# Norms applied as a per-partition scale and shift on turned tokens, tile by tile

### What is the reference?

```python
def rmsnorm(x, g):
    y = x * lax.rsqrt(jnp.mean(x * x, axis=-1, keepdims=True) + EPS)
    return y * g
def modulate(xn, shift, scale):
    return xn * (1.0 + scale) + shift
def adaln(cvec, w_ada, b_ada):              # six rows of 1024 per layer and kind of token
    return split(silu(cvec) @ w_ada + b_ada, 6)

for l in range(2):
    sh1, sc1, g1, sh2, sc2, g2 = adaln(cvec, w_ada[l], b_ada[l])
    h = modulate(rmsnorm(y, attn_norm[l]), sh1, sc1)
    y = y + g1 * (concat(attention, retention)(h @ w_in[l]) @ w_out[l])
    h = modulate(rmsnorm(y, ffn_norm[l]), sh2, sc2)
    y = y + g2 * (swiglu(h) if l == 0 else experts(h, top2(h @ w_router)))
```

### What was edited?

- Each tile is only multiplied by its root on ScalarE (scaled) and turned by TensorE (turn). Scale and shift are then applied on VectorE to the turned tile, where they are one number per partition: eight tensor_scalar operations of 128x128 a tile (feature). The high copy and the low subtraction read that result from SBUF.
- The modulation rows and norm weights are turned too (turn_rows, turned_rows); the spread of the first rows over the partitions is dropped, and of the spread rows of the other norms only those of the expert norm stay. There GpSimd makes the token-major tokens (token_major).
- The first pieces of each input projection and the second half of each output projection go tile by tile. The router's logits are made token-major, one tile at a time.
- Two x tiles are loaded ahead of the last chunk of the first modulation unit.
- The layer-1 input norm's last residual addition moves from VectorE to GpSimd. The splits of the first expert's third and fourth unit move behind the first gather selection.
- Of the 16 modulation chunks of layer 1's projection and retention, 8 remain; the other 8 stand in its attention.

```diff
-        ada_extra = [0] + [1] * (NC - 2) + [0]
-        ADA_RET = 2 * DK - sum(ada_extra)
-        assert ADA_RET == NT + 1
+        ada_extra = [[0] + [1] * (NC - 2) + [0], [0, 1, 0, 0, 1, 0, 0, 1, 0, 0, 1, 0, 0, 0]]
+        ADA_RET = NT + 1
+        assert [sum(q) for q in ada_extra] == [2 * DK - ADA_RET, DK - ADA_RET]
...
             for k in range(DK - ADA_RET, DK):
-                add_ada(l, 2, k)
-            if l == 0:
-                for k in range(DK):
-                    add_ada(1, 0, k)
+                add_ada(l, 2 - l, k)
+            for k in range(DK):
+                add_ada(1, 2 * l, k)
...
-                for q in chunks[:DK]:
+                for i, w in enumerate((attn_norm, ffn_norm)):
+                    sp.dma_start(nwraw[2 * DK * i:2 * DK * (i + 1), :], w.rearrange("l (k p) -> (l k) p", p=P)).then_inc(c_loaded, 16)
+                for q in chunks[:DK - 1]:
                     load(q, slot(q))
                 sp.dma_start(x[:, 0, :], x_prompt[0]).then_inc(x_loaded, 16)
-                sp.dma_start(x[:, 1:3, :], x_sample[0].rearrange("(t p) d -> p t d", p=P)).then_inc(x_rest, 16)
+                sp.dma_start(x[:, 1, :], x_sample[0, 0:P, :]).then_inc(x_loaded, 16)
+                load(chunks[DK - 1], slot(chunks[DK - 1]))
                 load(chunks[DK], slot(chunks[DK]))
+                sp.dma_start(x[:, 2, :], x_sample[0, P:2 * P, :]).then_inc(x_last, 16)
...
+                    def token_major(t):
+
+                        h = moe["htok"][:, t, :]
+                        pool.wait_ge(xr_made, NT * 3 + t + 1)
+                        pool.wait_ge(hT_psum, NT * 3 + t + 1)
+                        pool.wait_ge(scale_made, 1)
+                        link(g.tensor_tensor(h, h, modsb[:, KIND[t], 1, :], ALU.mult))
+                        g.tensor_tensor(h, h, modsb[:, KIND[t], 0, :], ALU.add).then_inc(htok_made, 1)
+
+                    if l == 0:
+                        norm_rstd(1)
+                    else:
+                        norm_rstd(3, (0, 1))
+                        token_major(0)
+                        norm_rstd(3, (2,))
+                        token_major(1)
+                        token_major(2)
...
+                        norm_rstd(2, (0, 1))
+                        pool.wait_ge(gated_made, 1)
+                        g.tensor_tensor(x[:, 2, :], x[:, 2, :], ffn["htok"][:, 0, :], ALU.add).then_inc(x2_made, 1)
+                        norm_rstd(2, (2,))
...
+                def scaled(n, m, t):
+
+                    act.wait_ge(rstd_made, NT * n + t + 1)
+                    s.activation(m["htok"][:, t, :], x[:, t, :], ACT.Copy, scale=pstat[:, t:t + 1]).then_inc(xr_made, 1)
+
+                def high(n, m, t, halves=(0, 1)):
+
+                    for b in halves:
+                        act.wait_ge(hT_f_made, 2 * NT * n + 2 * t + b + 1)
+                        s.activation(m["hTh"][:, 4 * b:4 * b + 4, P * t:P * (t + 1)], features(m, t, b),
+                                     ACT.Copy).then_inc(hT_hi_made, 1)
...
+                for t in range(2):
+                    square(0, mix[0], t, (x_loaded, 32))
+                    scaled(0, mix[0], t)
+                split_to(IN[0, 0]["m"])
+                high(0, mix[0], 0)
+                square(0, mix[0], 2, (x_last, 16))
                 split_to(IN[0, 0]["m"] + 1)
+                scaled(0, mix[0], 2)
+                high(0, mix[0], 1)
+                high(0, mix[0], 2)
...
-                        act.wait_ge(wr_loaded, 16)
-                        s.activation(moe["wrh"][:], moe["wr"][:], ACT.Copy).then_inc(wr_hi, 1)
                         for n in range(2):
                             expert_hi(act, s, 0, n)
-                        act.wait_ge(lgT_psum, 1)
-                        s.activation(moe["lgT"][:], psum[0][0:8, 0:TOK], ACT.Copy).then_inc(lgT_made, 1)
+                        token_high(1)
                         act.wait_ge(route_made, 1)
                         s.activation(moe["r"][:, 1, :, 0:1], moe["r"][:, 1, :, 0:1], ACT.Exp).then_inc(lg_exp, 1)
+                        token_high(2)
                         for n in range(2, AHEAD):
                             expert_hi(act, s, 0, n)
                         barrier(pool_too=True)
...
+                def turned_rows(u):
+
+                    l, k = divmod(u, ADA_UNITS)
+                    dve.wait_ge(modT_psum, u + 1)
+                    src = psum[MODT_BANK[u]][:].rearrange("p (c j q) -> p q j c", c=4, j=4)[:, 0:2]
+                    n = 2 * l + (k > 0)
+                    shift, scale = (modT[:, n, i].rearrange("p q (j c) -> p q j c", j=2) for i in range(2))
+                    if k < 2:
+                        last = v.tensor_copy(shift, src[:, :, 2 * k:2 * k + 2, :])
+                    if k != 1:
+                        w = nwT[:, n % 2, l, :].rearrange("p (j c) -> p j c", j=2)
+                        for q in range(2):
+                            last = v.scalar_tensor_tensor(out=scale[:, q], in0=src[:, q, 2 - k:4 - k, :], scalar=1.0, in1=w,
+                                                          op0=ALU.add, op1=ALU.mult)
+                    last.then_inc(modT_made, 1)
+                    dve.wait_ge(modT_made, u + 1)
+
+                def feature(n, m, t):
+
+                    dve.wait_ge(hT_psum, NT * n + t + 1)
+                    q = KIND[t]
+                    for b in range(2):
+                        for c_ in range(4):
+                            kt = 4 * b + c_
+                            last = v.tensor_scalar(features(m, t, b)[:, c_, :], psum[2 * t + b][:, P * c_:P * (c_ + 1)],
+                                                   modT[:, n, 1, q, kt:kt + 1], modT[:, n, 0, q, kt:kt + 1], ALU.mult, ALU.add)
+                        last.then_inc(hT_f_made, 1)
+
+                def low(n, m, t):
+
+                    for b in range(2):
+                        dve.wait_ge(hT_hi_made, 2 * NT * n + 2 * t + b + 1)
+                        c, ts = slice(4 * b, 4 * b + 4), slice(P * t, P * (t + 1))
+                        v.tensor_tensor(m["hTl"][:, c, ts], features(m, t, b), m["hTh"][:, c, ts].bitcast(f32),
+                                        ALU.subtract).then_inc(hT_made, 1)
+
+                def token_low(t):
+
+                    dve.wait_ge(hth_made, t + 1)
+                    v.tensor_tensor(moe["htl"][:, t, :], moe["htok"][:, t, :], moe["hth"][:, t, :].bitcast(f32), ALU.subtract)
+
+                make_modrow(0)
+                turned_rows(0)
+                feature(0, mix[0], 0)
+                split_to(IN[0, 0]["m"])
+                low(0, mix[0], 0)
+                split_to(IN[0, 0]["m"] + 1)
+                for t in (1, 2):
+                    feature(0, mix[0], t)
+                    low(0, mix[0], t)
...
                                                       in1=nw[:], op0=ALU.add, op1=ALU.mult)
-                    link(last)
-
-                def first_scale(kind):
-
-                    for hf in range(2):
-                        dve.wait_ge(spread_psum, 4 * kind + hf + 1)
-                        cs = slice(512 * hf, 512 * (hf + 1))
-                        last = v.scalar_tensor_tensor(out=modsb[:, kind, 1, cs], in0=psum[SPREAD_BANK[4 * kind + hf]][:], scalar=1.0,
-                                                      in1=nw[:, cs], op0=ALU.add, op1=ALU.mult)
-                    link(last)
...
-                def norm(n, m, between=None, after0=None):
-                    def scale(t):
-                        h = m["htok"][:, t, :]
-                        if n == 0 and t < 2:
-                            first_scale(KIND[t])
-                        dve.wait_ge(rstd_made, NT * n + t + 1)
-                        link(v.scalar_tensor_tensor(out=h, in0=x[:, t, :], scalar=pstat[:, t:t + 1],
-                                                    in1=modsb[:, KIND[t], 1, :], op0=ALU.mult, op1=ALU.mult))
-                        if n == 0:
-                            dve.wait_ge(shift_made, 4 if t else 2)
-                        v.tensor_tensor(h, h, modsb[:, KIND[t], 0, :], ALU.add).then_inc(htok_made, 1)
...
-                    def low(t):
-                        if n == 3:
-                            dve.wait_ge(hth_made, t + 1)
-                            v.tensor_tensor(moe["htl"][:, t, :], m["htok"][:, t, :], moe["hth"][:, t, :].bitcast(f32),
-                                            ALU.subtract)
...
-                    scale(0)
-                    if after0:
-                        after0()
-                    scale(1)
-                    low(0)
-                    scale(2)
-                    if between:
-                        between()
-                    low(1)
-                    low(2)
-
-                make_modrow(0)
-                dve.wait_ge(mod_loaded, 16)
+                    last.then_inc(scale_made, 1)
...
-                                dve.wait_ge(x1_made, 6 * l + n - 1)
```

(180 more changed lines are left out.)

256 lines of the change are left out of this document (131 added, 125 removed).

### What did one profiled run look like?

The page is one execution under the profiler, slowest core; times in us unless marked ns, Lnnn a source line. Parts: engine busy times, 40 slices in busy tenths (PEclk is TensorE's granted clock), DMA queues, the critical chain, the costliest instruction groups (busy, mean ns, idle before and its releaser), DMA issues.

```text
span 1376.8 us, 18410 instructions
## 1 busy us (share of the span) xinstructions
PE 1278.1 (93%) x6706; PEld 1062.3 (77%) x6707; DVE 844.1 (61%) x934; ACT 649.3 (47%) x818; POOL 211.9 (15%) x288
## 2 busy tenths in 40 slices
PE   6899988998999999989998898999999999999994
PEld 3677675778999999977666777788888888888872
DVE  0633565673342433463356676788888888987988
ACT  1433334432332322324233543477877877776771
POOL 1212922121000000021094212000000000000044
PEclk9999999999999999999999999999999999999998
DMA  9566664759443252336566043589989989889991
GB/s 343 206 234 241 224 191 154 216 161 370 169 151 124 94 180 92 100 114 249 184 232 206 29 126 97 205 314 367 333 327 365 336 329 362 334 331 344 340 373 46
DMA packets 99946, 316.43 MB, mean 230 GB/s; under 512 B 7552, under 2 KB 36448, under 8 KB 93744
## 3 DMA queue, kind: packets, MB, share of 16 engines
q1 hardware_dynamic: 89808, 280.73, 55.9%
q0 software_dynamic: 10080, 34.92, 7.9%
HBM read 298.28 MB, written 17.34 MB: 229 GB/s over the span
## 4 chain that ended last, share of the span: by engine, by line
PE 74%; DVE 11%; DMA 7%; issue 3%; ACT 3%; POOL 0%; PEld 0%; PEldq 0%; SPq 0%; ACTq 0%; DVEq 0%; POOLq 0%
PE bank L1705 15%; PE bank L1707 14%; PE bank L1706 14%; PE bank L698 6%; PE bank L681 4%; PE bank L683 4%; PE bank L682 4%; DMA raw<-in_w_in 4%; PE bank L1723 3%; DVE wlo L1371 2%; PE bank L752 2%; DMA raw<-in_w_ada 2%; PE bank L1879 2%; ACT whi L1151 1%; PE bank L1890 1%
## 5 line engine op out<-in xcount | busy, mean ns | idle before, releaser
L402 DVE TENSOR_TENSOR wlo<-raw,whi 128x1408 fp32r<-128x1408 f32 (+1 forms) x126 | 176.8, 1430 | 43.2 <-ACT whi L397 42.9
L402 DVE TENSOR_TENSOR wlo<-rawx,whi 128x1408 fp32r<-128x1408 f32 (+2 forms) x126 | 181.6, 1479 | 18.0 <-ACT whi L397 17.9
L397 ACT ACTIVATE whi<-raw 128x1408 fp32r<-128x1408 f32 (+1 forms) x126 | 150.7, 1215 | 70.1 <-PE bank L1707 69.9
L1371 DVE TENSOR_TENSOR wlo<-raw,whi 128x2048 fp32r<-128x2048 f32 (+3 forms) x42 | 87.8, 2094 | 139.0 <-ACT whi L1151 138.9
L1705 PE MATMUL bank<-whi,xeh 128*128 128x512 f32 (+1 forms) x432 | 163.5, 378 | 1.6 <-DVE wlo L402 1.3
L397 ACT ACTIVATE whi<-rawx 128x1408 fp32r<-128x1408 f32 (+2 forms) x126 | 150.9, 1214 | 29.8 <-PE bank L1707 28.9
L1707 PE MATMUL bank<-whi,xel 128*128 128x512 f32 (+1 forms) x432 | 162.1, 375 | 0.0
L1706 PE MATMUL bank<-wlo,xeh 128*128 128x512 f32 (+1 forms) x432 | 160.4, 371 | 0.0
L1151 ACT ACTIVATE whi<-raw 128x2048 fp32r<-128x2048 f32 (+3 forms) x42 | 72.3, 1722 | 172.6 <-DMA raw<-in_w_in 136.0
L1705 PE MATMUL bank<-whi,hTh 128*128 128x512 f32 (+2 forms) x336 | 126.6, 377 | 10.6 <-DVE wlo L1371 8.9
L1706 PE MATMUL bank<-wlo,hTh 128*128 128x512 f32 (+2 forms) x336 | 123.2, 367 | 0.0
(11 more groups left out here) (316 smaller groups left out, 2436.5 us busy)
## 6 DMA issues: line engine op xcount, KB each, us to landing
raw<-in_w_ada SPq DMA_DIRECT2D x48, 1024.0 KB, 6.7
raw<-in_w_exp_gate SPq DMA_DIRECT2D x36, 704.0 KB, 5.9
raw<-in_w_exp_up SPq DMA_DIRECT2D x36, 704.0 KB, 5.8
rawx<-in_w_exp_gate SPq DMA_DIRECT2D x36, 704.0 KB, 6.4
rawx<-in_w_exp_up SPq DMA_DIRECT2D x36, 704.0 KB, 6.7
raw<-in_w_exp_down SPq DMA_DIRECT2D x45, 512.0 KB, 5.5
rawx<-in_w_exp_down SPq DMA_DIRECT2D x45, 512.0 KB, 5.8
raw<-in_w_in SPq DMA_DIRECT2D x16, 1024.0 KB, 5.2
```

The lines of the kernel that those rows point to most:

```text
L397: s.activation(expert_split(wflat[0], n), expert_raw(n), ACT.Copy).then_inc(unit_hi, 1)
L402: v.tensor_tensor(expert_split(wflat[1], n), expert_raw(n), expert_split(wflat[0], n).bitcast(f32), ALU.subtract).then_inc(unit_lo, 1)
L1371: v.tensor_tensor(wlo[:, q["m"] % RING, 0:z], raw[:, q["n"] % RING, 0:z], whi[:, q["m"] % RING, 0:z].bitcast(f32), ALU.subtract).then_inc( ...
```

### What were the times without the change?

| | |
|---|---|
| median of the runs | 1384.18 us |
| the profiled execution | 1378.4 us, span 1376.8 us |
| busy share of the span | TensorE 93%, VectorE 61%, ScalarE 47%, GpSimd 15% |
| 33 to 52 us, first norm | TensorE busy 15.35 of 19 us, granted clock 0.85 |
| 278 to 315 us, layer 0 output projection and dense norm | TensorE 31.60 of 37, VectorE 32.29 |
| 578 to 607 us, layer 1 first norm | TensorE 24.49 of 29, VectorE 27.01, clock 0.94 |
| 607 to 720 us, layer 1 projection | TensorE 107.78 of 113, clock 1.00 |
| 843 to 877 us, expert norm and routing | TensorE 26.74 of 34, VectorE 29.93, clock 0.90 |
| 877 to 1376 us, experts | TensorE 468.61 of 499, DMA share 0.86 |

### What was expected?

Bound: the exposed TensorE-to-VectorE chain of each of four norms. 6 + 3.5 + 4.5 + 4 + 1 - 1.5 = 17.5 us, taken as 14.5 since chains may catch on one another: 1369.7 us, range 1361 to 1380.

### Did it help?

Slower: a run takes 0.58% more time than it did.

The changed kernel takes 1390.08 us (median of 20 runs) against 1382.67 us before (20 runs): a ratio of 1.0058, 95% interval 1.0041 to 1.0075. It is slower by some 7 to 8 us, where 14.5 us less was forecast. Its profiled execution took 1386.03 us with a span of 1384.4 us, 7.6 us longer than the span of before; it is one of the quicker of the 20 (1385.30 to 1396.28).

The account below looks back on a forecast made before the run.

Parts of the forecast that it names:

- Expert norm: Expert part's first gather selection, at 875.83 us before, 4 us sooner: router works per tile, GpSimd's about 20 us nearly fills the gap.
- The added turns of modulation rows: Five added turns of modulation rows cost about 2.5 us of TensorE, half of it already counted in the norms.
- The eight chunks: Chunks cost 8.3 us of TensorE wherever they stand: layer-1 projection gives that back, layer-1 attention pays it.
- 1 us for fewer waits: Layer-1 projection and attention: plus 1 us gained for fewer waits once the chunks are moved.
- First norm: Start: first two token tiles turned before the modulation arrives; first projection pieces end about 53 us, not 58.91, 6 us sooner.
- The 1 MB of x: Start: x loaded ahead of the last modulation chunk, a price of 3 us at 339 GB/s.
- Dense norm: Open stretch before the dense part, 300.4 to 315.06 us, loses 3.5 us, with tile 0 and part of tile 1 done earlier.
- Layer-1 norm: Layer-1 input norm, first pieces ending at 613.65 us before, loses 4.5 us as the last residual addition moves to GpSimd.
- The strongest way to the slower side: Late expert-norm scale rows, GpSimd ending after the router add 10 us; moved chunks cost 8 unreturned: 1388 us; slower chance 0.07.

### Why was the prediction wrong?

The change made the kernel slower by 0.58% because three costs that the forecast priced at little or nothing outweighed its gains: the expert norm, a new wait in layer 0's projection, and a lower matmul rate from tiles at other addresses. Four edits took most of this away: GpSimd's token-major operations cut from 1024 columns to 8, tile 2's turn put ahead of tile 1's router matmuls, the early turn of modulation rows put behind the projection, the tiles put 4,096 bytes above their old places. The kernel then took 1370.01 us against 1379.78 before: 0.63% faster. That shows the cause and is no time to be had, since the narrow operations leave the experts' tokens without scale and shift in 1016 columns. The stage times below are from one profiled execution of each kernel; the changed kernel's took 1386.03 us, its median is 1390.08.

- **Expert norm: 4 us sooner forecast, 11.1 us later measured. This is the largest miss.** From the first matmul of layer 1's output projection to the first gather, 64.86 us became 75.99, and 80.4 and 79.3 in two kernels that differ from the changed one only elsewhere (the rows' turn behind layer 0's projection, the tiles' places). GpSimd's two operations a tile were seen as a load on GpSimd alone and even counted too long (3.3 us each; they took 2.35 and 2.78). What failed is that their cost to VectorE beside them was put at nothing: its subtraction, whose operands now both lie in SBUF, took 2.1 us instead of 0.68. Cut to 8 columns, the GpSimd operations let it go at 0.685 us with the same operands, and the kernel's ratio fell from 1.0058 to 1.0005. The Trainium skill, "SBUF — State Buffer", section "Who interferes with whom", says that a VectorE instruction with two SBUF inputs contends with a GpSimd instruction that reads SBUF; the trace agrees, 2108 ns beside it and 685 ns without.
- **The order in the same norm was not in the forecast.** TensorE idled 5.76 us for tile 1's low part while tile 2's turn, ready since 847.6 us, stood behind it until 857.25, and the router then ran at 1.2 GHz (5.1 us for a tile's 24 matmuls, 2.7 at 2.4 GHz). With the turn put ahead alone the ratio fell from 1.0058 to 1.0020. VectorE's token-wide scale rows took another 2.35 us ahead of a residual, and TensorE waited 3.1 us for tile 0's scaled tokens before the last tile's pieces of the output projection. No run took the scale rows away; with the turn ahead and GpSimd narrow the stretch of 64.86 us before was still 68.1. Its end also hangs on TensorE's clock: the last batch of idle_work, which the first gather selection waits for, took 2.70 us at 2.4 GHz in the changed kernel and 5.04 at 1.2 GHz in the two kernels with 80.4 and 79.3 us.
- **Layer 0's projection: no change forecast, 5.4 us more measured.** The added turns of modulation rows were priced as 2.5 us of TensorE (the sum took 1.5 us for the half of it that is not in the norms). One of them stands in the middle of the projection and needs a row that VectorE makes in a list behind GpSimd's roots: TensorE waited 4.1 us and continued at the lower clock. With that turn behind the projection the stage took 111.63 us instead of 116.93 (111.51 before). The kernel's ratio fell by 0.0031, to an interval (1.0002 to 1.0051) that overlaps the changed kernel's, so what the whole gains is less sure than the stage.
- **Matmul rate: not in the forecast at all.** The new small tiles push every phase tile 1,408 bytes up, and the expert tiles stand in another order. The kernel before with nothing but these places moved took 25.27 instead of 24.87 us per dense turn and 52.52 instead of 52.00 us per expert on one chip, 7.2 us in sum (3.6 in the loop, 3.6 in seven experts), and gave part of it back in the layer-1 projection, where the changed kernel takes 95.9 us at these places and 97.7 at the restored ones. Net it cost 0.28% (0.05 to 0.50).
- **The eight chunks: right mechanism, the gain mis-sized.** Forecast was 8.3 us given back by layer 1's projection, the same paid in its attention, and 1 us for fewer waits. The projection gave 17.1 us (112.97 to 95.90) and the attention took 8.3 us (41.07 to 49.33). Of the 17.1 us, 8.3 are the chunks, 5.2 are idle time of TensorE (5.9 us became 0.7) and 1.8 come from the moved tiles; the last 1.8 are not accounted for.
- **First norm: 6 us forecast, 2.7 measured.** The step that both tiles are turned before the modulation arrives was a misreading: the turns stand behind the turned rows in TensorE's order and took 1.72 us at the lower clock; a tile's eight VectorE operations took 2.64 us, not 2.24; tile 2's turn came only at 47.6 us, behind tile 0's pieces. The 1 MB of x, priced at 3 us, made the last chunk's matmuls start only 0.5 us later, but they took 1.98 us at the lower clock instead of 1.11. Granted clock of the norm: 0.76 against 0.88.
- **Dense norm: 3.5 us forecast, 4.6 measured** (14.63 to 10.05 us open between the phases), less the turns that now stand inside the projection. This step held.
- **Layer-1 norm: 4.5 us sooner forecast, 0.5 later measured** (28.75 to 29.28). ScalarE squared tile 2 only at 601.6 us, behind tile 1's copies, and a weight split stood ahead of tile 2's VectorE part until 608.0. That the last addition left VectorE did not move this order.

The strongest way to the slower side that was named, late shared scale rows in the expert norm with GpSimd ending after the router, and chunks that are not paid back, had the right place and wrong causes, and its 1388 us came near 1390.08 by luck: the rows cost 2.35 us of VectorE, GpSimd's last operation ended at 864.7 us, 5.7 us ahead of the router's last matmul (870.4), and the chunks were paid back twice. The GpSimd work hurt through VectorE and TensorE's order. What stays open is why these places of tiles change the matmul rate; the runs show that they do.

### What carries over to other kernels?

Price an operation with its neighbours: moving the subtraction's operand from PSUM to SBUF cost nothing (682 against 685 ns) until GpSimd worked beside it (2108), and a GpSimd operation off the critical path can still stretch what is on it. When a step is put into the middle of a busy engine's list, follow its input back through the other engines' lists, and place what is ready ahead of what still waits. After adding even a small tile, compare the mean time of an unchanged matmul before and after: a stage that the change doesn't touch can move with the addresses.

### What did the runs show of the hardware?

- A VectorE subtraction of 128x512 with both operands in SBUF took 2108 ns beside GpSimd operations on SBUF of 2.35 to 2.78 us and 685 ns without them. In each of the three tiles the second subtraction ended 0.55 us behind the end of the GpSimd operation beside it.
- TensorE's rate in the unbroken dense loop changed with the places of the tiles: moved by 1,408 bytes, 132 matmuls took 25.27 instead of 24.87 us (1.6%), at a granted clock of 1.00 in both; at 4,096 bytes from the old place it was 24.87 again.
- GpSimd's 128x1024 operations took 2.35 us (product) and 2.78 us (sum) here, against 3.3 us for the product in the kernel before's final part.
